# Trailing-window means as shifted adds on VectorE instead of banded products on TensorE

### What does this kernel compute?

```python
def multiscale_pool(xb, w_pool, scale):          # windows 2, 4, 8, 16; one group of 128 features each
    xf = xb.astype(jnp.float32).reshape(b, s, POOL_GROUPS, POOL_GROUP_DIM)
    cs = jnp.cumsum(xf, axis=1)
    for g, win in enumerate(POOL_WINDOWS):
        csg = cs[:, :, g]
        lagged = jnp.pad(csg, ((0, 0), (win, 0), (0, 0)))[:, :s]
        count = jnp.minimum(t + 1, win).astype(jnp.float32)[None, :, None]
        pooled.append((csg - lagged) / count - xf[:, :, g])
    y = jnp.einsum('bsgc,gcd->bsgd', pooled, w_pool.astype(jnp.float32)).reshape(b, s, POOL_WIDTH)
    return y * scale
...
h = rms_norm(x, norm_g[i])
proj = h @ w_in[i]        # a_u a_v a_z b_x b_z c_q c_kv c_kr c_z d_q d_k d_v d_z gates
y_b = (multiscale_pool(b_x, pool_w[i], pool_scale[i]) * jax.nn.silu(b_z)) @ w_b_out[i]
```

### What was edited?

The pooling input is projected from the normalised input with features on partitions, in the order of groups 3, 2, 1, 0, each chunk one group. ScalarE copies it to SBUF behind 16 columns of zeros. VectorE makes the window sums with one to four shifted adds, corrects the first 16 columns, scales and subtracts the input in one pass; ScalarE and VectorE split the result. The product with ones that broadcasts the inverse norm moves ahead of av1, and the rope arguments of the first layer come later on VectorE. The pooling weights' products and the mix of the gating branch use banks 0 to 3, and bz1 runs ahead of the pooling products.

```diff
-            def windows(l, g, b):
-                m = tile(window, g, BAND)
...
-                for t in range(1, TB):
-                    n = BAND if t < TB - 1 else P
-                    q = ps[:, o + t * P:o + t * P + n]
-                    pe.matmul(q, bx_hi[:, t, ch], m[:, 0:n], start=False, stop=False, skip_group_check=True)
-                    last = pe.matmul(q, bx_lo[:, t, ch], m[:, 0:n], start=False, stop=t == TB - 1,
-                                     skip_group_check=True)
-                last.then_inc(w_ready, 1)
...
                 project_rows(l, "av0", 0, hx_hi, hx_lo, 4)
-                project_rows(l, "av1", 1, hx_hi, hx_lo, 4)
                 pe.wait_ge(n_diag, after(l))
                 pe.wait_ge(lat_taken, after(l))
                 pe.matmul(bank(0), ones[:], n_r[:], start=True, stop=True).then_inc(rb_ready, 1)
+                project_rows(l, "av1", 1, hx_hi, hx_lo, 4)
                 project_rows(l, "av2", 2, hx_hi, hx_lo, 4)
...
-                for i in range(4):
-                    project_rows(l, f"bx{i}", i, hx_hi, hx_lo, 0)
+                for i in (3, 2, 1, 0):
+                    w_hi, w_lo = chunk(l, f"bx{i}")
+                    for k in range(KD):
+                        if i == 3:
+                            pe.wait_ge(h_made, after(l * KD + k))
+                        last = mm3(bank(i), w_hi[:, k, :], w_lo[:, k, :], tile(h_hi, k), tile(h_lo, k), k == 0,
+                                   k == KD - 1)
+                    last.then_inc(done(l, f"bx{i}"), 1)
...
                 pe.wait_ge(lat_made, after(l * 3))
                 for t in range(TB):
-                    pe.wait_ge(bx_made, after(l * TB + t))
+                    pe.wait_ge(bx_copied, after(l * G + 3 - t))
                     mm3(bank(t), tile(ckvn_hi, t, P), tile(ckvn_lo, t, P), w_hi[:, 0:G, :],
                         w_lo[:, 0:G, :]).then_inc(v_ready, 1)
-                if l == 0:
-                    pe.wait_ge(windows_made, after(0))
...
+                project(l, "bz1", 4)
                 for g in range(G):
...
+                    pe.wait_ge(v_made, after(l * TB + g))
+                    pool_product(l, g, g)
...
+                def trail(g):
+                    w, cur = 2 << g, xb[:, g, :]
+                    for s in range(g + 1):
+                        o, a, shift = (trail_a, trail_b)[s % 2], PAD - (w - (2 << s)), 1 << s
+                        settle(dve.tensor_tensor(o[:, a:WIN], cur[:, a:WIN], cur[:, a - shift:WIN - shift], ALU.add))
+                        cur = o
+                    settle(dve.tensor_tensor(cur[:, PAD:2 * PAD], cur[:, PAD:2 * PAD], tile(edge, g, PAD), ALU.mult))
+                    dve.scalar_tensor_tensor(xb[:, g, PAD:WIN], cur[:, PAD:WIN], 1.0 / w, xb[:, g, PAD:WIN], ALU.mult,
+                                             ALU.subtract).then_inc(trail_made, 1)
+                    dve.wait_ge(trail_made, after(l * G + 3 - g))
...
+                settle(dve.memset(xb[:, :, 0:PAD], 0.0))
+                dve.wait_ge(bx_copied, after(l * G))
+                trail(3)
+                dve.wait_ge(bx_copied, after(l * G + 1))
+                trail(2)
                 norm_scaled(0)
                 norm_scaled(1)
                 norm_low(0)
                 norm_low(1)
...
+                trail(1)
+                pool_split(3)
+                pool_split(2)
...
+                trail(0)
                 for u, (o, h, gain) in enumerate((
                         (ckvn_lo[:], ckvn_hi[:], col(l, "ckv")),
...
                     gained_low(o, bank(4 + u), gain, h).then_inc(lat_made, 1)
+                pool_split(1)
+                pool_split(0)
```

More of the change, by code:

```diff
@@ L29 @@
 PAD = 16
-BAND = P + PAD
+WIN = PAD + SEQ
 LAT = 448
@@ L47, in chunk_order @@
 def chunk_order():
-    names = [f"lat{i}" for i in range(4)] + [f"av{i}" for i in range(4)] + [f"bx{i}" for i in range(4)]
+    names = [f"lat{i}" for i in range(4)] + [f"av{i}" for i in range(4)] + [f"bx{i}" for i in (3, 2, 1, 0)]
     names += ["bz0", "vp", "bz1", "bz2", "mix", "bz3"]
@@ L94 @@
 TRI = 1280
-WINDOW_BANKS, MIX_BANKS, BZ_BANKS, K_BANK = (4, 5, 6, 0), (0, 2, 3, 4), (7, 1, 6, 5), (6, 4)
+BZ_BANKS, K_BANK = (7, 4, 6, 5), (6, 4)
 MERGE_BANKS = (4, 5, 6, 0, 1, 2, 3, 7)
@@ L150, in build @@
         keep = sb("keep", [P, 1])
-        window = sb("window", [P, G * BAND], F32R)
-        edge_hi = sb("edge_hi", [P, G * PAD], F32R)
-        edge_lo = sb("edge_lo", [P, G * PAD], F32R)
+        edge = sb("edge", [P, G * PAD])
         cs_tok = sb("cs_tok", [P, TB, 2, HALF])
@@ L187, in build @@
         sz_b = at("sz_b", 2 * WIDE * 4, [P, WIDE], F32, act_at)
-        bx_hi, bx_lo = plan(0, 16, ("bx_hi", [TB, SEQ], F32R), ("bx_lo", [TB, SEQ], F32R))
+        xb, trail_a, trail_b = plan(0, 13, ("xb", [G, WIN], F32), ("trail_a", [WIN], F32), ("trail_b", [WIN], F32))
         n_sq, n_acc, n_r = plan(24, 32, ("n_sq", [2, SEQ], F32), ("n_acc", [SEQ], F32), ("n_r", [SEQ], F32))
@@ L200, in build @@
         (lat_sq,) = plan(71, 77, ("lat_sq", [TB, 3 * P], F32))
[L201 to L204, removed]
+        hi_3, lo_3, hi_2 = plan(65, 71, *[(n, [SEQ], F32R) for n in ("pool_hi3", "pool_lo3", "pool_hi2")])
+        lo_2, hi_1 = plan(79, 83, *[(n, [SEQ], F32R) for n in ("pool_lo2", "pool_hi1")])
+        lo_1, hi_0, lo_0 = plan(58, 64, *[(n, [SEQ], F32R) for n in ("pool_lo1", "pool_hi0", "pool_lo0")])
+        pool_hi, pool_lo = (hi_0, hi_1, hi_2, hi_3), (lo_0, lo_1, lo_2, lo_3)
         (krr,) = plan(83, 84, ("krr", [TB, 2, HALF], F32))
@@ L207, in build @@
                                        ("freq", [G + 1], F32))
[L208 to L211, removed]
+        (c_st,) = plan(16, 20, ("c_st", [CONSTS], F32))
         (cs_t,) = plan(22, 24, ("cs_t", [SEQ], F32))
@@ L227, in build @@
         (q_swap,) = plan(81, 83, ("q_swap", [TB, PAIR, 2, HALF], F32))
-        (k_swap,) = plan(67, 68, ("k_swap", [TB, 2, HALF], F32))
+        (k_swap,) = plan(13, 14, ("k_swap", [TB, 2, HALF], F32))
         d_hi, d_lo = plan(24, 40, ("d_hi", [WIDE], F32R), ("d_lo", [WIDE], F32R))
@@ L276, in build @@
             "hx_hi_made hx_made n_squared n_summed n_total n_var n_root n_diag rb_ready rb_made")
-        gain_diag, gain_ready, gain_taken, windows_made, h_scaled, h_hi_made, h_made = sems(
-            "gain_diag gain_ready gain_taken windows_made h_scaled h_hi_made h_made")
+        gain_diag, gain_ready, gain_taken, h_scaled, h_hi_made, h_made = sems(
+            "gain_diag gain_ready gain_taken h_scaled h_hi_made h_made")
         lat_squared, lat_var, lat_root, lat_scaled, lat_taken, lat_ready, lat_hi_made, lat_made = sems(
@@ L282, in build @@
             "ln_var ln_root ln_taken ln_scaled vn_hi_made ln_made")
-        bx_hi_made, bx_made, v_ready, v_hi_made, v_made = sems("bx_hi_made bx_made v_ready v_hi_made v_made")
-        w_ready, pool_hi_made, pool_made, p_ready, pooled, bz_tanh, b_made, b_hi_made, act_b_made = sems(
-            "w_ready pool_hi_made pool_made p_ready pooled bz_tanh b_made b_hi_made act_b_made")
+        bx_copied, trail_made, v_ready, v_hi_made, v_made = sems("bx_copied trail_made v_ready v_hi_made v_made")
+        pool_hi_made, pool_made, p_ready, pooled, bz_tanh, b_made, b_hi_made, act_b_made = sems(
+            "pool_hi_made pool_made p_ready pooled bz_tanh b_made b_hi_made act_b_made")
         mix_ready, mix_taken, krr_made = sems("mix_ready mix_taken krr_made")
@@ L344, in gathered @@
             w = w_in[l * SOURCES:(l + 1) * SOURCES]
-            whole = {"bz": lambda: S_BZ[i], "cz": lambda: S_CZ[i], "gb": lambda: S_M1 + 3 * i,
+            whole = {"bx": lambda: S_BX[i], "bz": lambda: S_BZ[i], "cz": lambda: S_CZ[i], "gb": lambda: S_M1 + 3 * i,
                      "gc": lambda: S_M1 + 3 * i + 1, "ga": lambda: S_M2 + 3 * i, "gd": lambda: S_M2 + 3 * i + 1,
@@ L372, in gathered @@
             rows_of = slice(2 * i, 2 * i + 2)
-            sources = {"lat": range(S_LAT, S_LAT + 4), "av": (S_AV, S_AV + 1, S_AV + 2, S_AV3), "bx": S_BX,
+            sources = {"lat": range(S_LAT, S_LAT + 4), "av": (S_AV, S_AV + 1, S_AV + 2, S_AV3),
                        "dv": range(S_H2 + 2, S_H2 + 2 + 6 * G, 6)}[kind]
@@ L530, in wake @@
                     pe.matmul(ps[:, 7 * 512:7 * 512 + P], ones[:], ones[:], start=True, stop=True)
-            def windows(l, g, b):
-                m = tile(window, g, BAND)
-                o = b * 512
-                ch = slice(g * P, (g + 1) * P)
-                pe.matmul(ps[:, o + PAD:o + BAND], bx_hi[:, 0, ch], m[:, PAD:BAND], start=True, stop=False,
-                          skip_group_check=True)
[L539 to L542, removed]
-                for t in range(1, TB):
-                    n = BAND if t < TB - 1 else P
-                    q = ps[:, o + t * P:o + t * P + n]
-                    pe.matmul(q, bx_hi[:, t, ch], m[:, 0:n], start=False, stop=False, skip_group_check=True)
```

(113 more changed lines are left out.)

### What did one profiled run look like?

One profiled execution on the slowest core, in us unless ns is written; L12 is line 12 of the kernel. 1 busy time (PEld: TensorE's weight loads), 2 busy tenths in 40 slices (PEclk: granted clock), 3 DMA queues, 4 the chain that ended last, 5 costly groups with the idle time before them and its releaser, 6 DMA issues.

```text
span 1388.3 us, 16214 instructions
## 1 busy us (share of the span) xinstructions
PE 1376.6 (99%) x6570; PEld 1160.2 (84%) x6570; DVE 687.0 (49%) x1015; ACT 560.2 (40%) x870; POOL 559.6 (40%) x236
## 2 busy tenths in 40 slices
PE   8999999999999999999999999999999999999998
PEld 7888888888888888888888888888888888888886
DVE  7876444245543343254767664441555632233733
ACT  5554453345552222224443654442555422222241
POOL 4434242433334444445354342424433344444442
PEclk9999999999999999999999999999999999999999
DMA  6313132222222233333343222223222232333332
GB/s 210 92 54 106 54 90 81 84 88 77 82 85 91 92 99 99 106 106 92 91 129 92 69 91 65 88 61 93 90 77 76 76 107 91 94 103 107 104 94 91
DMA packets 75210, 127.61 MB, mean 92 GB/s; under 512 B 8832, under 2 KB 45696, under 8 KB 75136
## 3 DMA queue, kind: packets, MB, share of 16 engines
q1 hardware_dynamic: 73904, 126.02, 29.9%
q10 hardware_dynamic: 1232, 0.55, 0.1%
HBM read 124.45 MB, written 2.10 MB: 91 GB/s over the span
## 4 chain that ended last, share of the span: by engine, by line
PE 97%; DVE 1%; DMA 1%; issue 1%; ACT 0%; SPq 0%
PE ps L467 31%; PE ps L469 31%; PE ps L468 31%; PE ps L738 1%; PE ps L776 1%; PE ps L672 1%; DVE n_acc L1309 1%; PE ps L654 1%; PE ps L783 0%; DMA w_raw<-w_in 0%; DMA par<-par_in 0%; PE ps L546 0%; ACT w_hi L945 0%; PE ps L547 0%; PE ps L581 0%
## 5 line engine op out<-in xcount | busy, mean ns | idle before, releaser
L442 POOL TENSOR_TENSOR w_lo<-w_raw,w_hi 128x1024 fp32r<-128x1024 f32 x225 | 552.9, 2460 | 784.5 <-ACT w_hi L945 784.5
L467 PE MATMUL ps<-h_hi,w_hi 128*128 128x512 f32 x1088 | 427.1, 393 | 0.0
L469 PE MATMUL ps<-h_hi,w_lo 128*128 128x512 f32 x1088 | 423.8, 389 | 0.0
L468 PE MATMUL ps<-h_lo,w_hi 128*128 128x512 f32 x1088 | 423.5, 389 | 0.0
L945 ACT ACTIVATE w_hi<-w_raw 128x1024 fp32r<-128x1024 f32 x227 | 238.4, 1054 | 186.6 <-PE ps L469 184.3
L469 PEld LDWEIGHTS ps<-h_hi,w_lo 128*128 128x128 f32 x1088 | 204.2, 188 | 42.8
L467 PEld LDWEIGHTS ps<-h_hi,w_hi 128*128 128x128 f32 x1088 | 204.4, 188 | 41.7 <-issue 0.5
L468 PEld LDWEIGHTS ps<-h_lo,w_hi 128*128 128x128 f32 x1088 | 204.4, 188 | 41.6 <-issue 0.5
L1721 DVE SCALAR_TENSOR_TENSOR m_part<-th,ps 128x512 f32<-128x512 f32 x48 | 33.0, 687 | 237.3 <-PE ps L469 237.1
L1163 ACT ACTIVATE th<-ps 128x512 f32<-128x512 f32 x48 | 28.7, 598 | 187.2 <-PE ps L469 187.2
L467 PE MATMUL ps<-w_hi,act_hi 128*128 128x512 f32 (+1 forms) x192 | 75.8, 395 | 3.2 <-DVE act_lo L1298 2.2
(11 more groups left out here) (341 smaller groups left out, 2016.8 us busy)
## 6 DMA issues: line engine op xcount, KB each, us to landing
w_raw<-w_in SPq DMA_DIRECT2D x172, 512.0 KB, 3.6
w_raw<-w_in SPq DMA_DIRECT2D x124, 128.0 KB, 2.5
w_raw<-w_in SPq DMA_DIRECT2D x36, 256.0 KB, 3.1
x<-x_in SPq DMA_DIRECT2D x8, 256.0 KB, 5.0
w_raw<-w_in SPq DMA_DIRECT2D x32, 64.0 KB, 2.2
out_x<-x SPq DMA_DIRECT2D x8, 256.0 KB, 3.0
rows<-rows_in SPq DMA_DIRECT2D x2, 768.0 KB, 6.7
p_raw<-p_in SPq DMA_DIRECT2D x2, 512.0 KB, 4.5
```

The source lines that it names most:

```text
L442: pool.tensor_tensor(w_lo_t[s][:], w_raw_t[s][:], w_hi_t[s][:].bitcast(F32), ALU.subtract).then_inc(w_lo_made, 1)
L467: pe.matmul(o, a_hi, b_hi, start=first, stop=False, skip_group_check=skip)
L468: pe.matmul(o, a_hi, b_lo, start=False, stop=False, skip_group_check=skip)
L469: return pe.matmul(o, a_lo, b_hi, start=False, stop=last, skip_group_check=skip)
```

### How fast was the old version?

| | before |
|---|---|
| median of 3 runs | 1388.95 us (1388.81 to 1390.88) |
| profiled execution, its own time | 1390.11 us |
| its span | 1388.3 us |
| TensorE products busy | 1376.6 us (99%) |
| VectorE busy | 687.0 us (49%) |
| ScalarE busy | 560.2 us (40%) |
| GpSimd busy | 559.6 us (40%) |
| chain that ended last | PE 97%, DVE 1%, DMA 1%, issue 1% |
| one weight split on GpSimd (line 442) | 2460 ns |
| granted TensorE clock, mean | 0.997 |

### What happened to the run time?

Run time went up by 0.66%.

The kernel became slower: 1399.02 us, median of 4 runs (1398.33 to 1399.46), against 1388.88 us of the kernel before on the same chip. The ratio is 1.0066, 95% interval 1.0054 to 1.0078; the forecast was 1383.0 us, faster.

What follows compares the result with a forecast made beforehand. The prediction took TensorE, 99% busy, to set the end: 9.8 us removed, less 2 for the earlier broadcast, less about 2 for holds, near 6 us won, giving 1383.0 us, range 1379.5 to 1387.0.

Steps and rivals of the forecast that it cites:

- 9.8 us of banded products leave TensorE: On TensorE, the banded products go: 4.9 us a layer with the time to the next issue, 9.8 us in two.
- About 10.6 us of new VectorE passes, which just fit on plain durations: VectorE, before the latent splits: ten adds and four fused passes, 7.9 us net of removed splitting, just fit in the second layer.
- Two or three holds use the margin and cost about 1 to 2 us a layer: VectorE's SBUF-only passes, held 0.7 to 2.77 us beside GpSimd's splits, use the margin and cost 1 to 2 us a layer.
- The normalised input is scaled some 4 us earlier: On VectorE, scaling the normalised input some 4 us earlier, with 7.15 us of second-layer idling, makes room for the new passes.
- A slower start after a gap: On TensorE, a slower start after a gap is included in the holds' cost of about 1 to 2 us a layer.
- About 1 us a layer for the earlier broadcast: On TensorE, the inverse-norm broadcast follows the first value chunk and waits for the latent values: about 1 us a layer.
- the other side: Trailing sums meet three GpSimd splits a layer, 2 us each; TensorE waits 5 us, restarts at half clock: 1392 us; slower 0.07.

### Why was the prediction wrong?

The main cause of the slowdown: the shifted adds put VectorE into one unbroken string of passes with two SBUF operands, and three weight splits of GpSimd (subtractions of 1024 columns, about 2.4 us each) hold that string for 6.3 us in each layer. The low part of the latent key and value input, which stands behind the sums in VectorE's queue, comes late; TensorE stops 7.1 us in the first layer and 5.7 us in the second before the value products, and restarts at the lower clock level for another 1.95 and 2.9 us. That is 17.7 us against 9.8 us won. With all the adds kept and only those three weight splits of each layer cut to 8 columns, TensorE keeping its number of products, the kernel took 1382.55 us, 0.9948 of the kernel before, where the changed kernel had 1.0066.

Point by point:

- "9.8 us of banded products leave TensorE": right. With the adds and the edge corrections left out of VectorE as well, so that no gap opened, the kernel took 1381.16 us, ratio 0.9938. That is 9.1 us below the kernel before.
- "About 10.6 us of new VectorE passes, which just fit on plain durations": right on the whole. With the three splits cut to 8 columns, all of them fitted but for 0.8 us in one layer. Two splits of pooled groups (1.3 us), which now also stand ahead of the latent split, were not counted.
- "Two or three holds use the margin and cost about 1 to 2 us a layer": this is the step that failed, as a size. By the prediction's own terms the margin was about 3 us a layer: 7.15 us of idling and 4 us of earlier scaling, less 7.9 us of new passes. With the three splits cut to 8 columns, the value products still came 0.8 us late in the first layer, and in the second the latent split was done only 0.7 us before they began. So there was almost no margin, and three holds of 2.0 to 2.2 us went through nearly whole: gaps of 7.1 and 5.7 us. With the slow restarts a layer lost 9.0 and 8.6 us where 1 to 2 us were priced, and the sum took the 1. In both layers every weight split that fell into the string met a pass with two SBUF operands, three of three.
- "The normalised input is scaled some 4 us earlier": wrong, and this was the margin. In the first layer the last low part was done at 62.65 instead of 63.64, only 1.0 us earlier; in the second it came 21.0 us behind the last scaling of the latents instead of 21.6. The broadcast did come earlier, and the loop began at 43.14 instead of 48.27. But in the first layer VectorE then waited 2.5 us for ScalarE, which has the rope sines and a weight rounding ahead of its first rounding in the loop, and 1.5 us halfway through for the rotary gain row, a TensorE product whose place did not change. In the second layer the wait for the gain row was 3.4 us. With that row's copy moved behind the loop, a hold of 2.75 us took the time instead in the first layer, and the kernel took 1408.94 us, since TensorE then waited for the copy.
- "A slower start after a gap" was counted inside those 1 to 2 us; it alone cost 1.95 and 2.9 us. At the lower level 512-column products start 0.43 us apart, and 0.23 us at the higher.
- "About 1 us a layer for the earlier broadcast": about 0.9 us in the second layer. In the first, TensorE reached the first gate chunk at 82.01 us instead of 81.88, 0.1 us later than before.
- The mechanism of the other side (three splits met, 5 us a layer, 1392 us) was named rightly; a slower kernel was given 7 chances in 100, and the price was still too low.

A smaller delay was not foreseen: ScalarE puts the copy of the pooling input, a weight rounding and, in the first layer, a table load ahead of the layer-norm root, and VectorE waited 2.1 us for that root in the first layer and 1.1 us in the second, against 0.3 before.

Where the latent split stands in the queue is a part of it: with the three latent splits ahead of the last sums the kernel took 1393.89 us, ratio 1.0029, one hold of each layer fell away, and a gap of 2.6 to 2.7 us appeared before the pooling products. How the holds and the adds share the loss can't be told apart further, since removing either closes the gap to 0.8 us or less.

The page "SBUF — State Buffer" of the Trainium skill, section "SBUF: two separate sides", says that VectorE and GpSimd share a port pair that the first comer locks for its whole instruction, and counts VectorE operations with two SBUF inputs among those that need it, against a GpSimd instruction that reads SBUF. By that rule a 16-column pass behind a GpSimd subtraction waits for its end, and this trace agrees: the pass that started at 79.37 took 2.37 us and ended at 81.74, with GpSimd done at 81.70.

### What carries over to other kernels?

When work moves off the busiest engine, price it on the new engine with what that engine shares: count the GpSimd instructions that fall into the stretch and add the rest of each of them once to an unbroken string of VectorE passes with two SBUF operands. Then look at what stands behind the new work in each in-order queue, and give no margin that the trace before does not show. A short gap on TensorE can also cost a restart at the lower clock, here 1.95 and 2.9 us on top of gaps of 7.1 and 5.7.

### What did the hardware show that was not expected?

- The hold does not grow with the pass: an edge correction of 16 columns, 0.17 us by itself, took 2.37 us beside a split of 1024 columns on GpSimd. GpSimd loses little in turn: its splits took 2.38 to 2.78 us in that stretch against 2.46 on average.
- A gap of 2.7 us on TensorE in the kernel with the reordered latent splits was followed by starts 0.23 us apart in the first layer, but by starts 0.43 us apart from the sixth product on in the second, after a gap of 2.6 us. In the kernel with the gain row's copy moved, a gap of 1.8 us was followed by starts 0.43 us apart as well, again from the sixth product on. Why some gaps led to the lower level and others did not stays open.
